# Three unread products on TensorE ahead of a wait, in every slot of the HGRN stage

## What was changed

In each of the 40 slots with an output group, TensorE makes three products of the identity with 512 columns of hT. They go to the bank bO, into which the output products that follow write with start=True, so that nothing reads them. They stand behind the waits for the masked scores (At_v), the squares of the group before (sq_a) and its gating (mixr_v), which free the bank, and ahead of the wait for the copied states (Sb_a).

```diff
                     if p:
                         e.wait_ge(s["sq_a"], p)
                         e.wait_ge(s["mixr_v"], p)
+
+                    for i in range(3):
+                        e.matmul(bO[:, 0:512], lhsT=identb, rhs=hT[:, i, 0:512], start=True, stop=True)
                     e.wait_ge(s["Sb_a"], p + 1)
                     if pu < 4:
                         for i in range(4):
```

## What the kernel has to compute

```
# HGRN2, per head, in chunks of the sequence
A       = einsum('bthk,btjhk,bjhk->bhtj', qc, decay, kc)
o_intra = einsum('bhtj,bjhv->bthv', A, vc)
o_inter = einsum('bthk,bhkv->bthv', qc * exp(G), S)
S_new   = exp(GL)[..., None] * S + einsum('bjhk,bjhv->bhkv', kdec, vc)
o       = o_intra + o_inter
y_h     = head_rms(o, hgrn_norm_g) * silu(hz)
...
out     = x + gate * dot(concat([y_h, y_m]), w_out)
```

## The kernel as it stood

| | before |
|---|---|
| time, median of 3 runs | 1226.06 us (1225.23 to 1229.71) |
| profiled execution | 1223.61 us |
| its span, slowest core (4) | 1222.0 us |
| spans of the cores | 1201.7 to 1222.0 us |
| TensorE matmuls, busy | 920.3 us (75%) |
| VectorE, busy | 640.9 us (52%) |
| ScalarE, busy | 455.6 us (37%) |
| chain that ended last, TensorE's share | 57% |
| granted TensorE clock of core 4, mean | 0.858 |

### One profiled run, no edit

The page is one execution under the profiler, slowest core; times in us unless marked ns, Lnnn a source line. Parts: engine busy times, 40 slices in busy tenths (PEclk is TensorE's granted clock), DMA queues, the critical chain, the costliest instruction groups (busy, mean ns, idle before and its releaser), DMA issues.

```text
span 1222.0 us, 21143 instructions; the slowest of 8 cores (1201.7 to 1222.0 us)
## 1 busy us (share of the span) xinstructions
PE 920.3 (75%) x6698; PEld 515.3 (42%) x6698; DVE 640.9 (52%) x1294; ACT 455.6 (37%) x864; POOL 310.2 (25%) x440
## 2 busy tenths in 40 slices
PE   1266887587867777655498879887988798889997
PEld 1233645253535354433254444443444444444443
DVE  3253656556556464645235563556354735556655
ACT  2335342434343424322254434443444434423222
POOL 4221040505050506052412222222222322230000
PEclk9978978688879788857599979896998699879999
DMA  9992022231523322233412451245124344466743
GB/s 176 220 207 53 2 38 70 57 86 37 109 48 95 64 79 56 71 80 87 126 42 76 107 117 46 71 102 122 31 81 110 96 80 113 107 162 119 192 162 115
DMA packets 88344, 116.40 MB, mean 95 GB/s; under 512 B 7930, under 2 KB 69918, under 8 KB 87728
## 3 DMA queue, kind: packets, MB, share of 16 engines
q1 hardware_dynamic: 73776, 88.81, 25.8%
q0 software_dynamic: 14464, 26.24, 13.8%
HBM read 105.46 MB, written 35.81 MB: 116 GB/s over the span
## 4 chain that ended last, share of the span: by engine, by line
PE 57%; DVE 16%; DMA 8%; issue 7%; ACT 6%; POOL 4%; DVEq 0%; POOLq 0%; ACTq 0%; SPq 0%
DVE arena L707 4%; DMA arena<-w_ada 4%; PE bD L517 3%; PE bA L517 3%; PE bC L1874 3%; PE bD L1874 3%; PE bC L517 3%; PE bA L1874 2%; PE bB L1874 2%; POOL mixT L1176 2%; PE bC L1224 2%; PE bB L1224 2%; PE bB L517 2%; PE bA L1224 2%; PE bD L1224 2%
## 5 line engine op out<-in xcount | busy, mean ns | idle before, releaser
L495 POOL TENSOR_TENSOR arena<-arena,rowmask_s 64x2048 bf16<-64x2048 bf16 x8 | 41.7, 5213 | 233.7 <-DVE arena L770 233.7
L1621 DVE SCALAR_TENSOR_TENSOR arena<-arena,gbc,bUT 128x512 f32<-128x512 f32 x64 | 47.6, 744 | 79.5 <-PE bUT L1338 79.5
L1603 DVE SCALAR_TENSOR_TENSOR arena<-arena,bO 128x257 f32<-128x257 bf16 x64 | 26.9, 421 | 91.5 <-PE bO L1309 86.5
L682 ACT ACTIVATE arena<-arena 128x512 bf16<-128x512 f32 x32 | 20.2, 630 | 142.3 <-DVE arena L755 142.3
L707 DVE TENSOR_TENSOR_SCAN arena<-msk,arena 128x512 f32<-128x512 f32 (+1 forms) x40 | 62.2, 1605 | 11.4 <-ACT arena L639 11.4
L1176 POOL TENSOR_TENSOR mixT<-arena 128x512 bf16<-128x512 f32 (+1 forms) x40 | 38.7, 988 | 97.3 <-DVE arena L1741 97.3
L517 PE MATMUL bA<-hT,wbuf 128*128 128x512 bf16 (+1 forms) x208 | 47.9, 380 | 19.0 <-DVE mixT L918 13.2
L475 POOL TENSOR_TENSOR mixT<-mixT,arena 128x512 bf16<-128x512 bf16 (+1 forms) x40 | 39.1, 994 | 73.2 <-DMA arena<-rsd 73.1
L517 PE MATMUL bC<-hT,wbuf 128*128 128x512 bf16 (+1 forms) x200 | 43.1, 363 | 15.3 <-ACT arena L629 15.3
L517 PE MATMUL bD<-hT,wbuf 128*128 128x512 bf16 (+1 forms) x200 | 50.4, 402 | 5.1 <-DVE mixT L885 5.1
L793 DVE TENSOR_TENSOR arena<-arena,bUT 128x512 f32<-128x512 f32 x32 | 22.0, 688 | 59.0 <-PE bUT L535 53.0
(11 more groups left out here) (482 smaller groups left out, 2331.5 us busy)
## 6 DMA issues: line engine op xcount, KB each, us to landing
arena<-sC SPq DMA_DIRECT2D x64, 256.0 KB, 2.7
oCs<-arena SPq DMA_DIRECT2D x64, 256.0 KB, 2.4
arena<-xp SPq DMA_DIRECT2D x16, 512.0 KB, 10.4
ohs<-arena SPq DMA_DIRECT2D x8, 1024.0 KB, 5.8
arena<-rsd SPq DMA_DIRECT2D x32, 256.0 KB, 3.4
wbuf<-xp SPq DMA_DIRECT2D x16, 512.0 KB, 4.3
wbuf<-w_h POOLq DMA_DIRECT2D x12, 512.0 KB, 7.3
mixT<-w_ada POOLq DMA_DIRECT2D x5, 1024.0 KB, 24.2
```

Of the source, the lines that this page charges most:

```text
L495: e.tensor_tensor(out=kexp, in0=kdtok2[m % 2][0:64, 0, :].unsqueeze(1).to_broadcast([64, 16, 128]), in1=rowmask.unsqueeze(2).to_broadcast( ...
L1621: e.scalar_tensor_tensor(out=Cin[r % 3], in0=Cin[r % 3], scalar=gbc[:, 16 + b, hm:hm + 1], in1=bUT.rearrange("p (a b) -> p a b", a=2)[:, : ...
```

## Forecast, written ahead of the run

TensorE and VectorE were taken to alternate, TensorE holding 57% of the span; 1.65 us a head over eight heads, 13 us, less about 1, gave 1226 + 12 = 1238 us, range 1229 to 1247.

## Timing with the edit

The edit cost 0.88% of the run time.

The kernel became slower: the ratio to before is 1.0088, with a 95% interval of 1.0056 to 1.0121. On the 1226.06 us of before that is 10.8 us (6.9 to 14.8), so about 1236.8 us. The ratio leaves out the runs in which cores of a die were slowed; with them, the medians over 17 runs of each kernel are 1242.4 us for the changed one and 1229.7 us for before. The profiled execution took 1229.22 us.

The account below looks back on a forecast made before the run.

Parts of the forecast that it names:

- 12 had been forecast: Whole kernel: 13 us lost over eight heads, less about 1 for the last head, added to 1226 us.
- Slots without a wait for the states: Sample, first and second prompt slots: products push the output products and all behind by 0.65 us, partly taken back.
- a wait of TensorE of 0.31 us: TensorE's wait for the copied keys, said to take back a part of the 0.65 us push.
- The third slot's own products: Third prompt slot: output products are followed by work waiting for ScalarE's logarithms, so nothing was counted.
- the forecast's credit for the second slot: Second prompt slot: a part of the 0.65 us taken back by a 0.31 us wait, leaving 0.45 us.
- 1.65 us in each of eight heads, less 1: Sum per head of 0.65, 0.55 and 0.45 us; about 1 us off for the last head's longer waits.
- The fourth prompt slot: TensorE waits over 3 us for the copied states; the products fit in even at half clock, 3 times 0.43 us.
- The strongest rival in the forecast: Projections at half clock, two a head, stay at 2.4 GHz: 27 us gained, 1211 us; faster by over 0.5% given 0.07.
- the clock's part: TensorE's clock gives little back: no added product stands in the 0.87 us waits before the half-clock projection.

## Afterwards

### Why the prediction was right, and which terms were off

**What sets the outcome.** The three unread products cost their own time on TensorE, 0.65 us a slot, wherever TensorE or what waits for its outputs was on the path, less the small gap that the first prompt slot had. Put only into the sample slot and first prompt slot of each head they made the kernel 0.8% slower (0.2 to 1.4%). Put only into the fourth prompt slot they changed nothing (ratio 0.9998). Put only into the second and third they made the HGRN stage 3.1 us longer on the six cores without a long stop, which the time of the whole kernel doesn't resolve (ratio 1.0022, 0.9978 to 1.0067). Six instead of three gave 2.6% (1.7 to 3.6%), and the first and second prompt slots each grew by a further 0.65 us. Cut to 128 columns, they cost nothing measurable (0.9999). So the loss follows the length of the products and the slots in which they stand. The changed kernel took 1.0088 times the time before (1.0056 to 1.0121), some 10.8 us; 12 had been forecast.

**Slots without a wait for the states.** Forecast were 0.65 us for the sample slot, 0.55 for the first and 0.45 for the second prompt slot: the products' time, less a part for a wait of TensorE of 0.31 us. Measured between the starts of the key transposes, in heads 2 to 6 (a fourth and a sample slot are counted with the head that follows): the first grew by 0.41 us, since the gap there was 0.25 us by starts. The sample slot grew by 1.00 us, where the products explain 0.65; the rest is taken up under the clock. The third slot's own products cost nothing, as had been forecast: with six in place of three it grew no further, while the second grew by 0.65.

The second slot's gap did not help, though on TensorE it seemed to: that slot grew by only 0.18 us where nothing disturbed it, and the third by 0.26. The outputs still came 0.65 us later, and VectorE takes its work in order: the gating of the outputs waits for their squares, and the updates of the states stand behind it. Core 5, the same head before and after: transposes of the second slot, gating, updates, and the output products of the fourth slot.

```profile
381.75 0.39 PE L593 MATMUL bA<-identb,mixT 128*128 128x128 bf16 x4
...
383.25 0.75 DVE L778 SCALAR_TENSOR_TENSOR mixT<-bO,P,mixT 128x512 bf16<-128x512 f32 x1 [0.49 <-ACT arena L694]
...
384.52 1.69 DVE L755 SCALAR_TENSOR_TENSOR arena<-arena,bUT 128x128 f32<-128x128 f32 x4
...
395.45 0.26 PE L606 MATMUL bO<-arena 128*128 128x128 bf16 x1 [3.38 <-ACT arena L682]
```

```profile
388.74 0.39 PE L593 MATMUL bA<-identb,mixT 128*128 128x128 bf16 x4
...
390.89 0.75 DVE L781 SCALAR_TENSOR_TENSOR mixT<-bO,P,mixT 128x512 bf16<-128x512 f32 x1 [1.14 <-ACT arena L697]
...
392.15 1.69 DVE L758 SCALAR_TENSOR_TENSOR arena<-arena,bUT 128x128 f32<-128x128 f32 x4
...
403.09 0.27 PE L609 MATMUL bO<-arena 128*128 128x128 bf16 x1 [1.25 <-ACT arena L685]
```

From the transposes to the updates it is 2.77 us before and 3.41 after, and to the fourth slot's output products 13.70 and 14.35 us: 0.65 in full. Nothing behind that takes it back up to the hq projection of the next head, which starts 15.3 us later in either kernel. With products only in the fourth slot, or only in the sample and first slots, the second of these lengths stayed at 13.7 us. So the forecast's credit for the second slot was wrong: it cost 0.65 us, not 0.45.

**How many heads lose.** The forecast took 1.65 us in each of eight heads, less 1. In fact heads 2 to 6 lost 2.04 us each, and heads 0, 1 and 7 only 0.5, 0.4 and 0.3. Of the 2.04 us, the products' own time makes 0.65 in the sample slot, 0.41 in the first and 0.65 in the second, 1.7 in all and so near the forecast. The remaining 0.34 us holds the clock and a stop of TensorE in one head. The first heads hold a long wait of TensorE for VectorE (13.2 us before, 13.1 after, core 4) and the last one waits for GpSimd and ScalarE. Too many heads and too little per head offset each other. The forecast of 1238 us was near partly for that reason, and that part was luck.

**The fourth prompt slot.** That the products are free there was right. The reason given was the wait of over 3 us for the copied states, into which they fit. That was only half of it. With the products put behind that wait, in this slot alone, the kernel was no slower either (ratio 0.9970, 0.9923 to 1.0017). A later wait for ScalarE shrank from 4.8 to 3.2 us on two of the cores looked at, and to 4.1 and 4.2 on the two others; on core 5 the time from the end of the first wait to the end of the later one stayed at 15.31 us. In that part of the head VectorE's scans and ScalarE's exponentials set the pace, and TensorE waits for them a second time.

**The clock.** The strongest rival in the forecast was that more work would keep TensorE at 2.4 GHz through projections that ran at half clock, for a gain of 27 us. It did not come about: the eight projection products behind the rounds that update the sample states took 3.62 us in the changed kernel, as they had in a head of before. The clock fell among those rounds, short products with waits of 0.87 us between them, where no added product stands. The Trainium skill, "TensorE: Matmul & The Clock Gate", section "A second HAM failure mode: psum-queue depth-cycling", tells of a kernel in which TensorE idles briefly but often between groups of products, and its clock swings between the two levels. The trace agrees, with its waits of 0.87 us between groups of four products; work added elsewhere made those projections no faster. What moved was the moment at which the clock fell and came back, by about a round. In heads 4 and 6 the sample slot took 18.3 us before and 20.1 after, 1.8 more with 0.65 of products in it. And with products only in the second and third slots it took 19.7 and 19.8, with none in it. The same page of the Trainium skill, Part 1, says that the moment of the change depends on a phase that is not tied to the kernel's start; the sample slots of before, at 18.3 to 19.7 us with the same code, fit that. The forecast had set the clock's part at nothing. Over heads 2 to 6 the 0.34 us a head that the products leave open come to some 1.7 us, and a part of it is the stop of TensorE in head 3. No run took the clock's part away by itself, so its size is not shown.

### What to carry to other kernels

Unread products to keep TensorE busy are paid at their full length wherever TensorE is on the path, less the gap next to them: read the idle time slot by slot, since the same 0.65 us was free in two of the five slots and cost 0.4 in one and all of its 0.65 in the two others. A gap is a credit only if nothing else waits for what comes later by it: in the second slot the gap on TensorE took in most of the products, and VectorE, which waits for the outputs, still came 0.65 us later. A summed wait does not show this: TensorE waited 19.1 us for the copied states over 350 us of the stage, all of it in seven places. Work added away from the gaps just before a stretch at half clock did not cure it here; filling those gaps themselves was not tried. A higher mean clock (0.871 for 0.863) is no gain by itself.

### What the hardware showed that was not expected

TensorE stopped inside a row of products with no wait in it. This is the second prompt slot of head 3 on core 0 of the changed kernel, timeline:

```profile
328.74 0.61 PE L584 MATMUL bB<-mixT,hT 128*128 128x128 bf16 x8
333.68 2.72 PE L584 MATMUL bB<-mixT,hT 128*128 128x128 bf16 x24 [4.34 <-issue]
```

The stop is 4.34 us on this core and 0.84 us on core 4 at the same products. It adds about 1.1 us to the mean of the second slot in one head, and left the clock at half for what came next. Cores 2, 3 and 6 of before had one of 1.1 to 1.7 us close by.

The trace holds a likely cause. The DMA view of the changed kernel has, within the stop of core 0 (331.2 to 332.5 us) and just ahead of that of core 4 (325.5 to 326.8 us), one packet of 16 KB on the queue of instructions:

```profile
q8 instruction: 1, 0.02, 5.1%
```

```profile
q8 instruction: 1, 0.02, 5.6%
```

On both cores TensorE went on 1.3 us after the packet had landed (332.4 and 333.7 us; 326.7 and 328.1 us), and the three stops of before ended 1.6 to 1.7 us after such a packet. So TensorE had most likely run out of loaded instructions. No run tried it, and why the packet came late on these cores is open.
